# V's first pages issued ahead of a barrier, and row sums spread by one product, in a hybrid decoder layer

### Which function is being tuned?

```python
def fox_attend(q, k, v, dq, dk, q_pos, k_pos):
    ...
        s = jnp.einsum('bqhd,bkhd->bhqk', qb, k, preferred_element_type=jnp.float32) * scale
        s = s + jnp.transpose(dqb, (0, 2, 1))[..., None] - dk_t
        mask = k_pos[None, :] <= qpb[:, None]
        s = jnp.where(mask, s, -jnp.inf)
        p = jax.nn.softmax(s, axis=-1)
        return jnp.einsum('bhqk,bkhd->bqhd', p.astype(v.dtype), v)
...
    past_k = cache_k[l][page_table].reshape(n_dec, n_pages * PAGE_SIZE, FOX_HEADS, FOX_DH)
    past_v = cache_v[l][page_table].reshape(n_dec, n_pages * PAGE_SIZE, FOX_HEADS, FOX_DH)
```

### What was edited?

Samples' value pages rotate through the three buffers from another start, so that sample 0's first four go over Q's high parts. GpSimd issues these four once the last prompt scores are done, then waits for the barrier, issues the other four of sample 0, zeroes sQ, and goes on with sample 1. In the prompt phase VectorE's reciprocal writes each of its 2 columns 64 times, into a 128 x 128 tile, and one product of that tile with the identity replaces the two narrow ones.

```diff
--- before.py
+++ after.py
@@ -321,6 +321,7 @@
         lf_out = cut(lf + 3 * T, 128)
         scan_ones = cut(lf + 3 * T + 128, L, rows=TS)
         r_rows = [cut(lf + 3 * T + 128 + L + P * i, P) for i in range(2)]
+        r_wide = [cut(lf + 3 * T + 128 + L + 2 * P + P * i, P) for i in range(2)]
         fkT, fvT, fqT = cut(0, T), cut(T, T), cut(2 * T, T)
 
 
@@ -342,7 +343,7 @@
 
         def value_page(b, t):
 
-            i = (2 * b + t // 4) % 3
+            i = (2 * b + t // 4 + 2) % 3
             return (sV[:, t % 4, :], sV[:, 4 + t % 4, :], sV_third[:, t % 4, :])[i]
 
         VALUES_LANDED = 64 * (2 * NB // 3)
@@ -875,19 +876,29 @@
                         pool.wait_ge(scores_ready, 16 * g + 16)
                         past_waits(pool, "pool")
                         pick_heads(g + 1)
+
+            def load_values(b, t):
+                page = pool.value_load(pages[0:1, bass.ds(b * NPG + t, 1)], min_val=0, max_val=NPHYS - 1)
+                pool.dma_start(value_page(b, t), cv_v[bass.ds(page, 1), :, :].rearrange("a p n -> p (a n)"))\
+                    .then_inc(values_landed(b, t // 4)[0], 16)
+
+            pool.wait_ge(scores_ready, 16 * G)
+            past_waits(pool, "pool")
+            for t in range(NPG // 2):
+                load_values(0, t)
             pool.wait_ge(kv_stored, 32 * G)
             phase_end(pool, "pool", 2)
 
 
+            for t in range(NPG // 2, NPG):
+                load_values(0, t)
             pool.memset(sQ, 0.0).then_inc(pool_zeroed, 1)
 
-            for b in range(NB):
+            for b in range(1, NB):
                 for t in range(NPG):
                     if t % 4 == 0 and 2 * b + t // 4 >= 3:
                         pool.wait_ge(spv_half, 2 * b + t // 4 - 2)
-                    page = pool.value_load(pages[0:1, bass.ds(b * NPG + t, 1)], min_val=0, max_val=NPHYS - 1)
-                    pool.dma_start(value_page(b, t), cv_v[bass.ds(page, 1), :, :].rearrange("a p n -> p (a n)"))\
-                        .then_inc(values_landed(b, t // 4)[0], 16)
+                    load_values(b, t)
 
             phase_end(pool, "pool", 3)
 
@@ -1616,11 +1627,11 @@
                             token_copy(g, 2, bank(6, 0, P, rows=TS), k_new_tok[:, bass.ds(g * P, P)])
 
                     def row_sums(e):
-                        at = 2 * (e // 2 % 2)
                         dve.wait_ge(probs_ready, 16 * g + e + 1)
                         if e >= 4:
                             dve.wait_ge(r_spread, NT * g + e // 2 - 1)
-                        v.reciprocal(rinv[:, at:at + 2], sums[:, e - 1:e + 1]).then_inc(rinv_ready, 1)
+                        v.reciprocal(r_wide[e // 2 % 2].rearrange("p (j d) -> p j d", d=DH),
+                                     sums[:, e - 1:e + 1].unsqueeze(2).broadcast_to([P, 2, DH])).then_inc(rinv_ready, 1)
 
                     for a in range(17):
                         e = a - 1
@@ -2219,12 +2230,7 @@
                         else:
                             pe.wait_ge(tok_copied, 6 * g + 6)
                         pe.wait_ge(rinv_ready, NT * g + i + 1)
-                        at = 2 * (i % 2)
-                        for j in range(2):
-                            last = mm(bank(7, 0, P)[DH * j:DH * j + DH, :],
-                                      rinv[:, at + j:at + j + 1].broadcast_to([P, DH]), ident[:, :], start=True,
-                                      stop=True)
-                        last.then_inc(r_spread, 1)
+                        mm(bank(7, 0, P), r_wide[i % 2], ident[:, :], start=True, stop=True).then_inc(r_spread, 1)
                         pe.wait_ge(pt_copied, 16 * g + 2 * i + 2)
                         if i:
                             pe.wait_ge(o_copied, NT * g + i + 1)
```

### Where does the old version spend its time?

The page is one execution under the profiler, slowest core; times in us unless marked ns, Lnnn a source line. Parts: engine busy times, 40 slices in busy tenths (PEclk is TensorE's granted clock), DMA queues, the critical chain, the costliest instruction groups (busy, mean ns, idle before and its releaser), DMA issues.

```text
span 1891.5 us, 36083 instructions
## 1 busy us (share of the span) xinstructions
PE 1818.4 (96%) x14184; PEld 1644.3 (87%) x14184; DVE 1047.8 (55%) x1719; ACT 783.0 (41%) x1353; POOL 243.7 (13%) x384
## 2 busy tenths in 40 slices
PE   4999999899999999999999999999999999999997
PEld 2778878667888888888888779999999999999996
DVE  4654353563554553311123456768685968595967
ACT  5555444442433333111112335555545454545453
POOL 2231120142111112110110151000000020000001
PEclk9999999999999999999999999999999999999999
DMA  8121112694121113433333533332433363333334
GB/s 297 34 48 47 25 47 80 210 366 143 32 61 52 51 34 102 132 111 114 100 101 125 164 121 112 90 104 77 110 90 90 90 151 90 105 91 96 91 89 95
DMA packets 225700, 197.23 MB, mean 104 GB/s; under 512 B 11929, under 2 KB 198602, under 8 KB 224522
## 3 DMA queue, kind: packets, MB, share of 16 engines
q1 hardware_dynamic: 205776, 138.77, 25.2%
q0 software_dynamic: 16880, 50.61, 9.3%
q10 hardware_dynamic: 2890, 5.73, 0.8%
HBM read 176.01 MB, written 19.06 MB: 103 GB/s over the span
## 4 chain that ended last, share of the span: by engine, by line
PE 88%; DVE 3%; ACT 2%; DMA 2%; issue 2%; POOL 1%; PEld 1%; SPq 1%; ACTq 0%; DVEq 0%; POOLq 0%; PEldq 0%
PE psum L286 26%; PE psum L2630 20%; PE psum L2641 17%; PE psum L2509 5%; PE psum L2557 3%; PE psum L2248 2%; PE psum L2309 2%; PE psum L2235 2%; PE psum L2303 1%; PE psum L2482 1%; PE psum L2210 1%; DMA w_raw<-in_w_out 1%; PE psum L2211 1%; PE psum L2428 1%; DMA mix<-in_x_prompt 1%
## 5 line engine op out<-in xcount | busy, mean ns | idle before, releaser
L2630 PE MATMUL psum<-h_hi,region_r 128*128 128x272 f32 x2048 | 344.1, 288 | 0.0
L2641 PE MATMUL psum<-region_r 128*128 128x272 f32 x2688 | 339.5, 288 | 0.7 <-DVE region_r L2000 0.4
L2641 PEld LDWEIGHTS psum<-region_r 128*128 128x128 f32 x2688 | 338.0, 188 | 1.5 <-DVE region_r L2000 0.7
L1957 DVE TENSOR_TENSOR region_r<-region,region_r 128x512 fp32r<-128x512 f32 x352 | 242.4, 691 | 151.5 <-ACT region_r L1344 149.2
L2630 PEld LDWEIGHTS psum<-h_hi,region_r 128*128 128x128 f32 x2048 | 291.4, 188 | 0.3 <-DVE region_r L1957 0.2
L1344 ACT ACTIVATE region_r<-region 128x512 fp32r<-128x512 f32 x352 | 220.5, 628 | 169.6 <-PE psum L2641 139.5
L286 PE MATMUL psum<-h_hi,w_hi 128*128 128x288 f32 (+1 forms) x1056 | 239.1, 335 | 1.9 <-issue 1.1
L286 PE MATMUL psum<-h_hi,w_lo 128*128 128x288 f32 (+1 forms) x1056 | 233.8, 330 | 0.0
L286 PE MATMUL psum<-h_lo,w_hi 128*128 128x288 f32 (+1 forms) x1056 | 233.6, 330 | 0.0
L2630 PE MATMUL psum<-h_lo,region_r 128*128 128x272 f32 x1024 | 211.9, 288 | 0.0
L286 PEld LDWEIGHTS psum<-h_hi,w_hi 128*128 128x128 f32 x1056 | 158.9, 188 | 26.2 <-issue 11.1
(11 more groups left out here) (394 smaller groups left out, 2504.9 us busy)
## 6 DMA issues: line engine op xcount, KB each, us to landing
region<-in_w_mlp_up SPq DMA_DIRECT2D x64, 512.0 KB, 5.4
region<-in_w_mlp_down SPq DMA_DIRECT2D x64, 512.0 KB, 5.0
w_raw<-in_w_in SPq DMA_DIRECT2D x44, 512.0 KB, 3.8
work<-in_ada_w POOLq DMA_DIRECT2D x32, 512.0 KB, 4.4
work<-in_cache_v POOLq DMA_DIRECT2D x44, 256.0 KB, 5.4
work<-in_ada_w SPq DMA_DIRECT2D x8, 1024.0 KB, 18.5
key_room<-in_cache_k SPq DMA_DIRECT2D x32, 256.0 KB, 5.3
work<-in_cache_k SPq DMA_DIRECT2D x32, 256.0 KB, 5.4
```

The source lines that it names most:

```text
L1957: v.tensor_sub(ring_lo[n % RING], weight_of(n), ring_hi[n % RING].bitcast(F32)).then_inc(mw_lo, 1)
L2630: last = mm(outs[half], w[n % RING][:, k, :], m[:, 4 * part + k, at:at + H], start=(part == 0 and k == 0 and w is ring_hi and m is h_hi), ...
L2641: done = mm(job_bank(FIRST_BANK[q] + i), w[n % RING][:, k, :], m[k][:, at, :], start=(k == 0 and w is ring_hi and m is high), stop=(k == 3 ...
```

### How long did it take before?

| what | value |
|---|---|
| time, median of 3 | 1891.57 us |
| time of the profiled execution | 1892.99 us |
| its span | 1891.5 us |
| granted TensorE clock, mean over the span | 0.993 |
| TensorE busy in the span | 96% |
| granted clock, 352.60 to 364.00 us (start of the sample phase) | 0.85 |
| TensorE busy in that stretch | 8.40 of 11.40 us |

### Faster or slower?

The edit cost 1.3% of the run time.

| | before | after |
|---|---|---|
| median | 1892.11 us | 1917.67 us |
| ratio, 95% interval | 1 | 1.0132 (1.0120 to 1.0144), +25.0 us |
| span of the profiled execution | 1891.5 us | 1917.1 us (+25.6) |
| first key transpose of the sample phase | 352.69 us | 374.01 us (+21.3) |
| from there to the first score product | 6.60 us | 11.24 us (+4.6) |

The account below looks back on a forecast made before the run. The prediction took the sample stage's opening to be bound by a chain of VectorE and TensorE behind the zeroing. Its terms 4.3 + 0.7 + 0.3 summed to 5.3 us slower; it forecast 1896.9 us, range 1892.6 to 1899.8.

Parts of the forecast that it names:

- V's earlier arrival buys nearly nothing: Sample stage: TensorE waits only 0.3 us for V in the whole stage, so earlier V loads gain almost nothing.
- Four issues ahead of the zeroing cost 4.3 us: Sample stage's opening: four issues at 1.15 us, about 4.6, less 0.3 us for closer first copies, delay the scores 4.3 us.
- 0.7 us for the clock: Sample stage's opening: longer TensorE idling may keep it at the lower clock for longer; 0.7 us added as an estimate.
- The one product gains nothing: Prompt heads: two full-width instructions take about 0.2 us against 0.16 for four narrow; no gain, or up to 0.1 us a block.
- The saving of 0.12 us a block: Prompt heads, strongest against: one product saves this in all 32 blocks, reciprocal hides; 3.8 us return, ending at 1892 us.
- The reciprocal grows to "perhaps 280" ns and is hidden in the long blocks: Prompt heads: reciprocal goes from 155 ns to perhaps 280, 32 times, hidden in long blocks, on the path in short ones.
- This term, put at 0.3 us together with the product: Prompt heads: the longer reciprocal and the one product together were set at +0.3 us.

### Why was the prediction wrong?

The main cause of the loss is the reciprocal. Written to 128 columns in place of 2 it takes 942 ns in place of 155, 32 times, on the chain that sets the pace of the prompt heads. With the wide reciprocal alone, its tile spread by the two narrow products as before, the kernel was 0.97% slower (0.80 to 1.14), 18.4 of the 25.0 us. With only V's part changed (its loads, its buffers, the place of the zeroing) it was 4.9 us slower. The two add up to 23.3 us, and the 1.7 us left lie within the intervals.

- **V's earlier arrival buys nearly nothing: right.** With V's part alone and the zeroing of sQ first after the barrier, the ratio was 1.0000 (0.9990 to 1.0009). TensorE waited for V's pages for 0.3 us before and for 0.3 us in that kernel.
- **Four issues ahead of the zeroing cost 4.3 us: right. 0.7 us for the clock: right on the average, in part by luck.** VectorE's first key copy waits for the zeroing, which moved behind four issues 1.15 us apart. With V's part alone the opening of the sample phase grew from 6.60 to 11.13 us, and the kernel was 0.26% slower (0.14 to 0.37), 4.9 us against 5.0 forecast. The clock's share was not steady. In that kernel's trace TensorE sat idle for 4.41 us in the opening and then worked at a granted clock of 0.50 (the level of 1.2 GHz) from 364 to 368 us; the first sample's scores took 1.1 us longer than before. Over its ten runs the time went from 1893.3 us at a mean granted clock of 0.994 to 1902.2 us at 0.990.
- **The one product gains nothing: right.** With the one product on constant weights, the reciprocal left narrow and the scaling by the row sums left out, the ratio was 1.0000 (0.9991 to 1.0010). The saving of 0.12 us a block, which was named as the strongest case against the forecast, is not there either.
- **The reciprocal grows to "perhaps 280" ns and is hidden in the long blocks: here the prediction failed.** This term, put at 0.3 us together with the product, measured 19.1 us with both, and 18.4 us with the reciprocal alone. No row stood behind the 280 ns: the trace of before had reciprocals of 2 columns (155 ns) and of 1 (144 ns) only, too short to show a price by column beside the fixed one. 280 ns is near what other operations of 128 columns took there (a multiplication 288 ns, a copy 281). From 2 to 128 columns the reciprocal grew by 787 ns, 6.2 ns for each of 126 columns, while a plain copy into the same tile took 227 ns. The Trainium skill, "VectorE: DVE Perf Modes", section "First, the fixed hardware budget", describes the reciprocal as an iterative division on two of VectorE's slices with a repeat count of 8, where an add needs one slice. The trace agrees in so far as the reciprocal took about four times the copy's time. The Trainium skill gives no time for a column; at the 0.96 GHz of that page ("Specifications"), 6.2 ns are an estimated 6 cycles.
- **Why it was not hidden.** In VectorE's program the reciprocal stands ahead of the copy that the next products read and of the next maximum, which ScalarE's exponential and then TensorE's transposes wait for; and TensorE's own product waits for the reciprocal. The copy behind it started 0.86 us later instead of 0.08, and TensorE waited for the reciprocal in 27 of 32 blocks, 17.2 us in all. The long blocks paid like the short ones. These are two long blocks of the last pair (24 and 28 value products) in the timeline before, their reciprocals 5.39 us apart:

```profile
338.37 0.15 DVE L1623 RECIPROCAL rinv<-sums 128x2 f32<-128x2 f32 x1
...
343.76 0.16 DVE L1623 RECIPROCAL rinv<-sums 128x2 f32<-128x2 f32 x1
```

With the wide reciprocal and the one product, V's part as before, they are 6.11 us apart, and TensorE stands idle for each:

```profile
356.94 0.94 DVE L1623 RECIPROCAL work<-sums 128x128 f32<-128x128 f32 x1
...
358.02 0.46 PE L2223 MATMUL psum<-ident,work 128*128 128x128 f32 x2 [0.55 <-DVE work L1623]
...
363.05 0.94 DVE L1623 RECIPROCAL work<-sums 128x128 f32<-128x128 f32 x1
...
364.14 0.46 PE L2223 MATMUL psum<-ident,work 128*128 128x128 f32 x2 [0.50 <-DVE work L1623]
```

Of the 25.2 us that 32 longer reciprocals add, 20.0 reached the end of the prompt heads in that trace, about 80%. With a narrow reciprocal, a drain and a wide copy the delay was 0.37 us in place of 0.08, 9.3 us for 32, and 7.8 us arrived: a like share. VectorE's mean busy share (55% before, 56% after) showed none of this.

In the trace after, the prompt heads lost 1.3 us more (21.3) than with the wide reciprocal and the one product alone (20.0). Up to the second reciprocal of the last pair the changed kernel was 0.3 us ahead of the other, and from the third on 1.3 us behind. Between these two reciprocals TensorE ran at the lower clock in the changed kernel and not in the other (last section). That the clock makes this difference is argued from the two traces; no run tested it.

### What carries over to other kernels?

Price an operation that grows from a few columns to many by a row of that same operation at a like size: 155 ns at 2 columns said nothing of the price of a column, and at 128 columns the division took 942 ns where a multiplication took 288. To repeat a value, divide the short column and let the product's weights repeat it, as the two narrow products did (the one product was no faster), or copy the result: the copy took 227 ns, though on this chain it still cost 7.4 us. When work is moved around a barrier, look at what it now stands ahead of: a 0.2 us zeroing that another engine waits for has to stay first.

### What did the runs show of the hardware?

A reciprocal on VectorE took 155 ns for 2 columns and 942 ns for 128, fp32. The 128 were 2 columns read repeatedly; a copy with that read took 227 ns.

Two kernels with nearly the same pauses of TensorE got different clocks. Each row below gives a stretch in us, its length, the busy time (and number of instructions) of PE, PEld, DVE, ACT and POOL, the granted clock, the DMA share and GB/s. The changed kernel:

```profile
332.00:336.00 4.00, 2.36 (x18) 2.08 (x19) 3.04 (x6) 2.12 (x9) 1.73 (x4) 1.00 0.51 154
336.00:340.00 4.00, 3.75 (x20) 2.50 (x22) 2.45 (x6) 2.40 (x8) 0.51 (x1) 0.70 0.98 320
340.00:344.00 4.00, 4.00 (x19) 2.63 (x17) 1.74 (x4) 1.51 (x6) 0.00 (x0) 0.50 0.85 261
```

The kernel with the wide reciprocal and the one product, V's part as before:

```profile
332.00:336.00 4.00, 2.21 (x17) 1.90 (x17) 3.00 (x8) 2.42 (x9) 1.42 (x4) 1.00 0.48 134
336.00:340.00 4.00, 3.07 (x22) 2.16 (x24) 2.73 (x8) 2.09 (x8) 0.81 (x1) 1.00 0.94 311
340.00:344.00 4.00, 3.30 (x30) 2.27 (x28) 2.78 (x6) 2.46 (x8) 0.00 (x0) 1.00 0.98 274
```

TensorE was busy for 2.36 and 2.21 of the 4 us up to 336 us. After that the first fell to a granted clock of 0.50, the level of 1.2 GHz, by 340 us, and the second kept 2.4 GHz. Why one fell and the other did not, these rows do not show. What the fall went with can be read from the second and third reciprocal of the last pair. In the changed kernel they are 5.37 us apart:

```profile
337.99 0.94 DVE L1633 RECIPROCAL work<-sums 128x128 f32<-128x128 f32 x1
...
343.36 0.94 DVE L1633 RECIPROCAL work<-sums 128x128 f32<-128x128 f32 x1
```

In the other kernel, at the full clock, 3.80 us:

```profile
338.29 0.94 DVE L1623 RECIPROCAL work<-sums 128x128 f32<-128x128 f32 x1
...
342.09 0.94 DVE L1623 RECIPROCAL work<-sums 128x128 f32<-128x128 f32 x1
```
